# Rotary score products of two query blocks on the two row halves of TensorE

### What is the reference?

```python
# 4 heads; per head 128 plain columns and 64 rotary columns
qm = (rms_norm(mq, g) @ mq_up).reshape(B, L, 4, 128 + 64)
qm_nope, qm_pe = qm[..., :128], axial_rope(qm[..., 128:])   # no rope for the prompt
k_nope, v = split(ckv @ mkv_up)                              # per head
k_pe = axial_rope(mpe)                                       # 64 columns, shared by all heads
scores = (qm_nope @ k_nope.T + qm_pe @ k_pe.T) * 192 ** -0.5
out = softmax(scores) @ v * silu(mg)
```

### What was edited?

The rotary keys are made on both halves of the partitions: the 64 key columns of each token block are copied beside themselves (VectorE) or loaded twice (cache), so that their transpose fills 128 partitions. The rotary queries of odd blocks are turned onto partitions 64 to 127, those of even blocks stay on 0 to 63, and the other half of each stays zero; one memset of the whole query tile takes the place of two memsets of upper halves. For the 512 own keys of a sample unit of mixer D, the plain products of two blocks are issued first, and then their two rotary products, each with 64 rows, on the lower and the upper 64 rows of the array, into two banks. The products with the cached keys and those of the prompt keep 128 rows.

```diff
--- before.py
+++ after.py
@@ -348,10 +348,11 @@
         ztm, v_all = view(0, NT, 5, WC), view(6400, NT + 1, WC)
         rope, g_rows = view(7936, TS, 384), view(9472, 3, P)
         q_up, kv_up = view(9856, 2, 768), view(11392, 1024)
-        c_k, c_ckv, c_kpe = view(12416, 2 * P), view(12672, P), view(12800, ROPE)
+        c_k, c_ckv, c_kpe = view(12416, 2 * P), view(12672, P), view(12800, 2 * ROPE)
         oq, ok = view(13056, H, TOK), view(15616, 2, TOK + P)
         mqT, ckvT = view(17152, 2, TOK), view(18432, TOK + P)
         qnT, qpT = view(19200, H, TOK), view(21760, H, TOK)
+        qflat = view(24320, NT * WC)
         qpe, knT = view(24320, NT, WC), view(25600, H, TOK + P)
         vm, kpT = hflat[:, 0:3072].rearrange("p (t n) -> p t n", t=NT + 1), hflat[:, 3072:3072 + TOK + P]
         prob = [view(0, H, 640), view(2560, H, 640)]
@@ -483,6 +484,10 @@
         def wait_chunk(eng, i):
             eng.wait_ge(w_landed[slot_of[i]], 16 * (slot_of[:i].count(slot_of[i]) + 1))
 
+        def rope_rows(t):
+
+            return slice(ROPE * (t % 2), ROPE * (t % 2) + ROPE)
+
         def toks(t):
             return slice(t * P, t * P + P)
 
@@ -738,13 +743,11 @@
             pool.dma_start(kv_up, a["mla_kv_up"][0]).then_inc(odd_in, 16)
             pool.dma_start(c_k, a["cache_gqa_k"][0, 0].rearrange("t h d -> t (h d)")).then_inc(odd_in, 16)
             pool.dma_start(c_ckv, a["cache_mla_ckv"][0, 0]).then_inc(odd_in, 16)
-            pool.dma_start(c_kpe, a["cache_mla_kpe"][0, 0]).then_inc(odd_in, 16)
+            pool.dma_start(c_kpe.rearrange("p (r c) -> p r c", r=2),
+                           a["cache_mla_kpe"][0, 0].unsqueeze(1).broadcast_to([P, 2, ROPE])).then_inc(odd_in, 16)
 
             wait_full(pool, start["in_g"] + 11)
-            nc.gpsimd.memset(kpT[ROPE:P, :], 0.0).then_inc(wide_zero, 1)
-            pool.wait_ge(wide_zero, 1)
-            nc.gpsimd.memset(qpT[ROPE:P, :, :], 0.0).then_inc(wide_zero, 1)
-            pool.wait_ge(wide_zero, 2)
+            nc.gpsimd.memset(qpT, 0.0).then_inc(wide_zero, 1)
             pool.wait_ge(onorm_ready, NT)
             wait_drained(pool, in_f[5][NT - 1])
             pool.dma_start(out["new_gqa_k"][0, 0].rearrange("t h d -> t (h d)"), ztm[:, TP, 2, :]).then_inc(stored, 16)
@@ -1134,13 +1137,13 @@
                     f += 1
                     wait_full(act, f)
                     nc.scalar.activation(ckvT[:, toks(t)], bank(f)[:, 0:P], ACT.Copy)
-                    nc.scalar.activation(kpT[0:ROPE, toks(t)], bank(f)[0:ROPE, P:2 * P], ACT.Copy).then_inc(free(f), 1)
+                    nc.scalar.activation(kpT[:, toks(t)], bank(f)[:, P:2 * P], ACT.Copy).then_inc(free(f), 1)
                 else:
                     wait_full(act, f)
                     nc.scalar.activation(ok[:, :, toks(t)], bank(f)[:, 0:2 * P].rearrange("p (h c) -> p h c", h=2),
                                          ACT.Copy)
                     nc.scalar.activation(ckvT[:, toks(t)], bank(f)[:, 2 * P:3 * P], ACT.Copy)
-                    nc.scalar.activation(kpT[0:ROPE, toks(t)], bank(f)[0:ROPE, 3 * P:4 * P], ACT.Copy)\
+                    nc.scalar.activation(kpT[:, toks(t)], bank(f)[:, 3 * P:4 * P], ACT.Copy)\
                         .then_inc(free(f), 1)
 
             for n, dst in ((0, qnT),):
@@ -1172,7 +1175,9 @@
             for t in range(NT):
                 f = start["tr_qpe"] + t
                 wait_full(act, f)
-                nc.scalar.activation(qpT[0:ROPE, :, toks(t)], bank(f)[0:ROPE, :].rearrange("p (h c) -> p h c", h=H),
+                half = rope_rows(t)
+                act.wait_ge(wide_zero, 1)
+                nc.scalar.activation(qpT[half, :, toks(t)], bank(f)[half, :].rearrange("p (h c) -> p h c", h=H),
                                      ACT.Copy).then_inc(free(f), 1)
 
             def exponentials(u):
@@ -1720,7 +1725,7 @@
                     turn4(f + 1, lambda h: ztm[:, t, 2 + h // 2, (h % 2) * P:(h % 2) * P + P])
                     wait_free(pe, f + 2)
                     nc.tensor.transpose(bank(f + 2)[:, 0:P], ztm[:, t, 4, 0:P], idn)
-                    nc.tensor.transpose(bank(f + 2)[0:ROPE, P:2 * P], ztm[:, t, 4, P:P + ROPE], idn)\
+                    nc.tensor.transpose(bank(f + 2)[:, P:2 * P], ztm[:, t, 4, P:2 * P], idn)\
                         .then_inc(full(f + 2), 1)
                 else:
                     pe.wait_ge(odd_in, 160)
@@ -1728,7 +1733,7 @@
                     for h in range(2):
                         nc.tensor.transpose(bank(f)[:, h * P:h * P + P], c_k[:, h * P:h * P + P], idn)
                     nc.tensor.transpose(bank(f)[:, 2 * P:3 * P], c_ckv, idn)
-                    nc.tensor.transpose(bank(f)[0:ROPE, 3 * P:4 * P], c_kpe, idn).then_inc(full(f), 1)
+                    nc.tensor.transpose(bank(f)[:, 3 * P:4 * P], c_kpe, idn).then_inc(full(f), 1)
 
             wait_drained(pe, start["tr_att"] + 3 * NT)
             qw = q_up.rearrange("p k (h c) -> p k h c", h=H)
@@ -1773,7 +1778,12 @@
                     wait_drained(pe, start["q_pe"] + t)
                 wait_free(pe, f)
                 for h in range(H):
-                    ins = nc.tensor.transpose(bank(f)[0:ROPE, h * P:h * P + P], qpe[:, t, h * ROPE:(h + 1) * ROPE], idn)
+                    if t % 2:
+                        src = qflat[:, WC * t + (h - 1) * ROPE:WC * t + (h + 1) * ROPE]
+                        ins = nc.tensor.transpose(bank(f)[:, h * P:h * P + P], src, idn)
+                    else:
+                        ins = nc.tensor.transpose(bank(f)[0:ROPE, h * P:h * P + P], qpe[:, t, h * ROPE:(h + 1) * ROPE],
+                                                  idn)
                 ins.then_inc(full(f), 1)
 
 
@@ -1781,24 +1791,37 @@
                 kind, h0 = UNITS[u]
                 f = units[u]["s"]
 
-                def product(o, h, q, keys):
+                def rope_product(o, h, t, keys):
+                    half = rope_rows(t)
+                    return nc.tensor.matmul(o, qpT[half, h - 4, toks(t)], kpT[half, keys], start=False, stop=True,
+                                            tile_position=(half.start, 0))
+
+                def product(o, h, t, keys):
                     if h < 4:
-                        return mm(o, oq[:, h, q], ok[:, h // 2, keys])
-                    mm(o, qnT[:, h - 4, q], knT[:, h - 4, keys], True, False)
-                    return mm(o, qpT[:, h - 4, q], kpT[:, keys], False, True)
+                        return mm(o, oq[:, h, toks(t)], ok[:, h // 2, keys])
+                    mm(o, qnT[:, h - 4, toks(t)], knT[:, h - 4, keys], True, False)
+                    return mm(o, qpT[:, h - 4, toks(t)], kpT[:, keys], False, True)
 
                 if kind == "sample":
                     wait_free(pe, f)
                     for g in range(4):
-                        ins = product(bank(f)[:, g * P:g * P + P], h0, toks(g), toks(NT))
+                        ins = product(bank(f)[:, g * P:g * P + P], h0, g, toks(NT))
                     ins.then_inc(full(f), 1)
-                    for g in range(4):
-                        wait_free(pe, f + 1 + g)
-                        product(bank(f + 1 + g), h0, toks(g), slice(0, LS)).then_inc(full(f + 1 + g), 1)
+                    if h0 < 4:
+                        for g in range(4):
+                            wait_free(pe, f + 1 + g)
+                            product(bank(f + 1 + g), h0, g, slice(0, LS)).then_inc(full(f + 1 + g), 1)
+                    else:
+                        for pair in ((0, 1), (2, 3)):
+                            for g in pair:
+                                wait_free(pe, f + 1 + g)
+                                mm(bank(f + 1 + g), qnT[:, h0 - 4, toks(g)], knT[:, h0 - 4, 0:LS], True, False)
+                            for g in pair:
+                                rope_product(bank(f + 1 + g), h0, g, slice(0, LS)).then_inc(full(f + 1 + g), 1)
                 else:
                     wait_free(pe, f)
                     for g in range(4):
-                        ins = product(bank(f)[:, g * P:g * P + P], h0 + g, toks(TP), toks(TP))
+                        ins = product(bank(f)[:, g * P:g * P + P], h0 + g, TP, toks(TP))
                     ins.then_inc(full(f), 1)
 
             def turn_probabilities(u):
@@ -1830,7 +1853,6 @@
                 ins.then_inc(full(f), 1)
 
             wait_drained(pe, start["tr_qpe"] + NT - 1)
-            pe.wait_ge(wide_zero, 2)
             scores(0)
             scores(1)
             for u in range(len(UNITS)):
@@ -2395,7 +2417,8 @@
                     chained(rotate(z[:, 4 * P:6 * P], 2, P, rope[:, t, 0:P], rope[:, t, P:2 * P]))
                     ins = rotate(z[:, 9 * P:9 * P + ROPE], 1, ROPE, rope[:, t, 2 * P:2 * P + ROPE],
                                  rope[:, t, 2 * P + ROPE:2 * P + 2 * ROPE])
-                ins.then_inc(onorm_ready, 1)
+                chained(ins)
```

(1 more changed line is left out.)

### What did one profiled run look like?

How to read it: one execution, slowest core, us unless ns; L and a number is a source line. 1 busy time by engine, 2 the same in 40 slices (tenths; PEclk the granted TensorE clock), 3 DMA queues, 4 the chain that set the end, 5 groups by cost and what they waited for, 6 DMA issues and landing times.

```text
span 1072.3 us, 13198 instructions
## 1 busy us (share of the span) xinstructions
PE 1035.4 (97%) x5239; PEld 715.4 (67%) x5239; DVE 506.9 (47%) x1101; ACT 312.1 (29%) x770; POOL 115.7 (11%) x166
## 2 busy tenths in 40 slices
PE   7999999999999999999999999999999999999996
PEld 2445555554665567886988888788755746565886
DVE  3752322798956468578388223000075246453004
ACT  3152120201112356421201224111440467444113
POOL 4010000030300141100052112000000300010001
PEclk8999999999999999999999999999999999999999
DMA  9642435111222200100052004542212100000102
GB/s 282 221 154 79 157 118 190 46 45 35 79 90 79 79 1 1 40 2 20 1 177 86 13 1 131 165 147 79 79 47 71 53 1 1 1 1 0 40 1 98
DMA packets 68419, 78.05 MB, mean 73 GB/s; under 512 B 2699, under 2 KB 64134, under 8 KB 68359
## 3 DMA queue, kind: packets, MB, share of 16 engines
q1 hardware_dynamic: 63810, 68.96, 20.2%
q0 software_dynamic: 2432, 7.53, 2.2%
q10 hardware_dynamic: 2117, 0.73, 0.3%
HBM read 73.70 MB, written 3.51 MB: 72 GB/s over the span
## 4 chain that ended last, share of the span: by engine, by line
PE 86%; DVE 8%; ACT 4%; DMA 1%; issue 1%; ACTq 0%; POOLq 0%; POOL 0%; DVEq 0%
PE ps L1225 78%; PE ps L1388 5%; PE ps L1255 2%; DVE xreg L2285 1%; DMA phase<-in_hyena_sin_freq 1%; DVE phase L2293 1%; ACT phase L1190 1%; PE ps L1265 1%; ACT hT L895 1%; DVE xreg L2014 1%; DVE pad L2211 0%; DVE pad L2218 0%; DVE xreg L2309 0%; DVE phase L2439 0%; DVE pad L2196 0%
## 5 line engine op out<-in xcount | busy, mean ns | idle before, releaser
L1225 PE MATMUL ps<-hT,wring 128*128 128x512 f32 (+2 forms) x1376 | 364.3, 424 | 2.5 <-ACT hT L895 2.5
L1225 PEld LDWEIGHTS ps<-hT,wring 128*128 128x128 f32 x1376 | 204.9, 191 | 155.1 <-issue 152.4
L1225 PE MATMUL ps<-phase 128*128 128x128 f32 (+3 forms) x464 | 136.6, 434 | 11.8 <-ACT phase L823 3.3
L1225 PE MATMUL ps<-wring,mix 128*128 128x256 f32 x560 | 122.0, 379 | 0.8 <-DVE mix L2449 0.8
L1225 PEld LDWEIGHTS ps<-wring,mix 128*128 128x128 f32 x560 | 106.0, 190 | 15.2 <-DVE mix L2449 1.0
L1225 PEld LDWEIGHTS ps<-phase 128*128 128x128 f32 (+1 forms) x464 | 73.1, 191 | 64.5 <-issue 46.8
L1225 PE MATMUL ps<-wring,hT 128*128 128x256 f32 (+1 forms) x480 | 100.7, 371 | 1.7 <-DVE hT L1994 1.7
L1225 PEld LDWEIGHTS ps<-wring,hT 128*128 128x128 f32 x480 | 88.5, 190 | 12.3 <-issue 2.3
L1911 DVE TENSOR_REDUCE modc<-ps 128x4 f32<-128x16 f32 x24 | 4.1, 173 | 150.3 <-PE ps L1265 149.7
L1388 PEld LDWEIGHTS ps<-ident,phase 128*128 128x128 f32 x400 | 44.9, 141 | 10.4 <-issue 4.9
L1388 PE MATMUL ps<-ident,phase 128*128 128x128 f32 x400 | 49.2, 274 | 2.1 <-DVE phase L2223 1.4
(11 more groups left out here) (327 smaller groups left out, 1214.4 us busy)
## 6 DMA issues: line engine op xcount, KB each, us to landing
wring<-in_mod_w SPq DMA_DIRECT2D x24, 1024.0 KB, 5.2
wring<-in_even_in_w SPq DMA_DIRECT2D x16, 1024.0 KB, 6.8
wring<-in_odd_in_w SPq DMA_DIRECT2D x9, 1024.0 KB, 5.9
wring<-in_odd_out_w SPq DMA_DIRECT2D x4, 1024.0 KB, 5.1
wring<-in_even_out_w SPq DMA_DIRECT2D x3, 1024.0 KB, 7.9
xreg<-in_x_sample SPq DMA_DIRECT2D x1, 2048.0 KB, 15.1
xreg<-in_x_sample POOLq DMA_DIRECT2D x1, 2048.0 KB, 8.1
out_y_sample<-xreg SPq DMA_DIRECT2D x4, 512.0 KB, 2.6
```

Of the source, the lines that this page charges most:

```text
L1225: return nc.tensor.matmul(o, l, r, start=first, stop=last)
```

### How long did it take before?

| | us |
|---|---|
| median of 3 runs (1072.95 to 1074.53) | 1072.98 |
| the profiled execution, its own time / its span | 1074.42 / 1072.3 |
| TensorE busy with matmuls | 1035.4 (97%) |
| VectorE busy | 506.9 (47%) |
| ScalarE busy | 312.1 (29%) |
| GpSimd busy | 115.7 (11%) |
| share of TensorE in the chain that ended last | 86% |
| mean granted TensorE clock | 0.992 of full |

### Faster or slower?

| | before | after |
|---|---|---|
| median of the timed runs, us | 1074.03 (11 runs, 1072.95 to 1074.65) | 1071.47 (11 runs, 1069.73 to 1072.63) |
| span of the profiled execution, us | 1072.3 | 1069.1 |
| TensorE busy, us | 1035.4 | 1029.2 |

A forecast was written before the change was run, and what follows sets the result against it. TensorE was taken to bound the attention stage; 6.8 us of overlap less 0.9 for mode entries, 0.9 for a wait and 0.2 for wider key transposes gave 4.8 us saved. Forecast 1068.2 us, range 1065.8 to 1072.2.

The forecast's parts named there:

- Overlap of the halves: Attention scores on TensorE: two rotary products run together, a pair costing about 0.85 instead of 1.71 us; eight pairs save 6.8 us.
- only one of the two passes overlaps: Rival for the paired float32 rotary products on TensorE: one pass overlaps, time near 1071 us; no separate chance given.
- The change of mode: TensorE entering and leaving the tiled mode around each pair: about 0.11 us, so about 0.9 us for eight entries.
- A wait behind one unit: TensorE waiting for VectorE's gating before one unit: one more maximum of 0.70 us and its small operation, 0.9 us taken back once.
- The preparation: Ahead of the scores: wider key transposes cost about 0.2 us; added key copies lie ahead of TensorE's gate projections, VectorE done long before.

### Why the prediction had the right sign and twice the size

The forecast gain was 4.8 us, the measured one 2.6. The main cause of the measured outcome: two 64-row products on different halves of the array do run at the same time, but each pair is a separate trip into the 64-row mode, and the trip costs 0.40 us out of the 0.86 us that the overlap saves. Eight such trips cost 3.2 us where the forecast had 0.9: 2.3 of the 2.9 us by which its 4.8 us lie above the 1.9 us that the trace gives to the change. (That is the distance from TensorE's last key transposes to its first product of the output projection, 157.97 us before and 156.09 after.) A unit here is one head's scores for four query blocks, two pairs; there are four units.

- **Overlap of the halves: right.** The forecast took it from the modulation products, which run on four strips of 32 columns. A pair of rotary products took 1.06 us instead of 1.71, and the records of its two products start 0.01 us apart in both passes. With the rotary queries of all blocks on the lower half, so that both products of a pair use the same rows, the pair took 1.91 us and the kernel 1076.26 us instead of 1071.47. So the two passes of a float32 product do not stand in the way, and a 64-row product on its own is as long as a 128-row one, with records 0.43 us apart in both. The Trainium skill, page "TensorE: Matmul & The Clock Gate", section "Why this matters for your kernels", says the latter of products with 32 rows: same time alone, gain from running side by side. This trace agrees for 64 rows: 0.43 us from record to record alone, 1.06 us for a pair side by side. The forecast had also named a rival, that only one of the two passes overlaps, with about 1071 us. The measured 1071.47 us comes near that figure, but not by that way: three passes of 0.43 us would be 1.29 us for a pair before any change of mode, and it took 1.06.

- **The change of mode, put at 0.11 us for a pair: wrong, 0.40 us measured.** This is the step that failed. The 0.11 was what a group of column-strip products took above four full rounds, counted from its own first start (735.74) to the next operation's first start (736.74). Such a window leaves out the late start of the group's first product and what the operations behind it pay. Counted in the same trace from the last full-array start ahead of the group (735.43) to the full-array product that follows it and two small transposes (737.01), it takes 1.58 us, where five steps of 0.216 and two transposes of 0.109 make 1.30: 0.28 us, not 0.11. And the strips' weight loads are short, 0.11 us against the 0.19 of the rotary products. In the changed kernel the starts around a pair lie 0.52, 0.54, 0.52 and 0.54 us apart instead of 0.43: one late start and one weight load that nothing hides, on the way in and again on the way out. Eight pairs pay 8 x 0.40 = 3.2 us, where 0.9 had been set down. With the four rotary products of a unit in one trip instead of two, the unit's own-key scores fell from 5.85 to 5.44 us. The Trainium skill, page "TensorEngine Tiling (Array Packing)", section "Key Properties", says that changing the tiling mode drains TensorE; the late starts of 0.09 us agree.

- **A wait behind one unit, put at 0.9 us: right in place, a little small in size, and the wrong engine.** The forecast had one maximum more on VectorE standing behind the scores. That maximum is hidden: it runs while ScalarE takes the exponentials of the block before it. What stands behind the last product is two blocks' exponentials on ScalarE (2.16 us) where there had been one block's (1.14), and the normalising behind them on VectorE takes 2.62 us instead of 2.37. The scores of head 5 are issued between the turns and the values of the prompt unit, which are short (0.44 and 0.99 us, against 2.18 and 4.29 of a sample unit before), so TensorE has little to do meanwhile. That unit's gain of 0.92 us was lost whole and 0.16 us more: 12.81 us from its first own-key product to the next unit's first, against 12.65 before and 12.65 again with this unit alone put back in the old order (1071.69 us for the kernel).

- **The preparation, put at 0.2 us: too small, 0.71 us measured.** The wider key transposes cost 0.17 us, near the forecast, but not on TensorE, which takes 1.09 us for a block's transposes as before. It is ScalarE's copies of them out of PSUM, 128 x 128 instead of 64 x 128, that are slower: in the chain each takes 0.17 us instead of 0.14 to 0.15. Not foreseen were 0.54 us in ScalarE's five copies of the turned rotary queries: going to lower and upper partitions in turn, they follow each other at 0.62 us instead of 0.48, and TensorE waits for the last (1.45 us instead of 0.91). With all on the lower half the pace was 0.48 again. Whether the alternation or the upper half does it was not tried. With the preparation alone, and all scores in the old order, the kernel took 1073.85 us, beside 1073.63 for the kernel before.

The new sum: 8 x 0.86 = 6.9 us of overlap, less 3.2 us for changes of mode, less 1.1 us in the wait, less 0.7 us of preparation, is 1.9 us, as the trace shows. The timed gain is 2.6 us (1.5 to 3.5). The forecast time, 1068.2 us, was taken from a median of 1072.98 us over 3 runs of the kernel before; over 11 runs it is 1074.03, so about 1.1 of the 3.3 us between 1068.2 and the measured 1071.47 is that starting point. The profiled spans differ by more, 3.2 us, since the execution before ran part of one early stretch at the lower clock (0.81 against 1.00 granted, 1.3 to 1.4 us); those spans must not be taken for the effect.

### What carries over to other kernels?

Count trips into a tiled mode, not products: in this kernel a trip into the 64-row mode and back, with 128-column float32 weights, cost 0.40 us, half of what one pair of 512-column products gained, so put as many small products as the banks allow into one trip; four rotary products in one trip instead of two took 0.41 us off a unit. Then look at what stands behind the last product: a later finish of several banks at once moves consumer work behind the producer, and where the next unit waits, the gain is gone. Read a switching price from the last start before the group to the second start after it, never from the group's own first start.

### What did the runs show that was not expected?

- A weight load of 0.19 us is hidden under the running product within one mode, and not across a change of mode, in either direction (0.54 us from one start to the next instead of 0.43).
- ScalarE's 64 x 512 copies out of PSUM overlap their successor when all stay on the lower half of the partitions (0.48 us apart, 0.59 us long), and do not when the halves alternate (0.62 us apart).
